# Seven quarter products in place of eight in the MLPs' second products

### What is the reference?

```python
def sq_relu_mlp(h, w_up, w_down):
    return jnp.square(jax.nn.relu(h @ w_up)) @ w_down
...
        x = x + sq_relu_mlp(rmsnorm(x, norm2[l]), w_up[l], w_down[l])
        if l == N_A_LAYERS - 1:
            cmp_new, slc_new, win_new = shared_kv_rows(x, kv_norm, w_kv, ks_norm, kw_norm)
...
```

### Which lines change?

The down product of a slice is a matrix product of 512 hidden features by 1,024 outputs. It is now done for each of four pairs of output chunks as a 2 x 2 block product: output chunks (2 rows) by halves of 544 tokens (2 columns), with the 512 hidden features as two halves of 256. In Winograd's form of Strassen's scheme this takes seven products of blocks (256 hidden features by 128 outputs by 544 tokens) in place of eight. A block product is 2 chunks of hidden features x 3 split passes x 2 matmuls of 128 x 272, 12 matmuls; a slice has 28 of them where it had 8 tiles of 36 matmuls of 128 x 364. The up tiles stay.

The operands now are sums and differences of quarters. GpSimd makes the 4 sums of weight quarters of each pair (128 x 256 each), VectorE the 4 differences of hidden quarters of each half (128 x 544 each); each of the seven operands is then split into high and low by ScalarE and VectorE. The products have four PSUM slots of two banks in turn. Every product is added to x by VectorE (128 x 544); the first three of each seven belong to two quarters of the result, and are also copied by ScalarE into the space of the hidden tile and added to another quarter of x by GpSimd. During an MLP x therefore holds sums of quarters: GpSimd converts it at the start (8 operations of 128 x 544), and VectorE converts it back in the last slice. The order of the last slice's chunks, the sums of squares for the stage after the first MLP (ScalarE and GpSimd in place of GpSimd alone), the places of several tiles and the packing of the down weights follow from it.

```diff
-MLP_M = 12
+HT = (TP + TS) // 2
+QT = HT // 2
+PRODUCTS = 7
+TERMS = 4 * PRODUCTS
+MLP_M = 4 + TERMS
+FINAL_ORDER = (1, 0, 3, 2, 5, 4, 7, 6)
...
+def x_quarter(st, pair, row, col):
+    return st.x[:, 2 * pair + row, col * HT:(col + 1) * HT]
+def term_target(i):
+    return ((1, 1), (1, 1), (1, 1), (1, 1), (0, 0), (1, 0), (0, 1))[i]
...
+def a_part(st, slot, i):
+    raw = [st.raw[:, slot, n * 256:(n + 1) * 256] for n in range(4)]
+    return (raw[0], st.s1[:, :], raw[2], st.s2[:, :], raw[1], raw[3], raw[1])[i]
...
+def b_part(st, p, i):
+    a, b = st.r[:, 2 * p, :], st.r[:, 2 * p + 1, :]
+    return (a[:, 0:HT], st.t1[:, :], a[:, HT:2 * HT], st.t2[:, :], b[:, 0:HT], st.t1[:, :], b[:, HT:2 * HT])[i]
...
+def term_copy(st, i):
+    return (st.r[:, 2, 0:HT], st.r[:, 2, HT:2 * HT], st.r[:, 3, 0:HT])[i]
...
+def pe_mlp(pe, st, u0, m0, n0, stage, norm):
+    def product(s, j, i):
+        m, first = s * MLP_M + m0, j == 0
+        term = j * PRODUCTS + i
+        if i < PRODUCTS - 1:
+            pe.wait_ge(st.c_lo, s * 24 + (24 * n0 + 6 * j + i + 1))
+        else:
+            pe.wait_ge(st.w_split, s * MLP_U + (u0 + 4 + j + 1))
+        if first and i == 0:
+            pe.wait_ge(st.acc_free, s * MLP_M + (m0 + 3))
+        elif first and i < 4:
+            pe.wait_ge(st.acc_free, s * MLP_M + (m0 + 4))
+        else:
+            pe.wait_ge(st.acc_free, s * MLP_M + (m0 + 4 + term - 3))
+        if i >= 4:
+            pe.wait_ge(st.copied, s * 12 + (12 * n0 + 3 * j + i - 3))
+        for k in range(2):
+            if first:
+                pe.wait_ge(st.b_lo, s * 2 * PRODUCTS + (2 * PRODUCTS * n0 + PRODUCTS * k + i + 1))
+            for n_pass, (w, h) in enumerate(((st.chi, st.bh[i]), (st.chi, st.bl[i]), (st.clo, st.bh[i]))):
+                for n in range(2):
+                    ins = pe.matmul(st.terms[term % 4][:, n, :], w[:, i, k * P:(k + 1) * P],
+                                    h[:, k, n * QT:(n + 1) * QT], start=(k == 0 and n_pass == 0),
+                                    stop=(k == 1 and n_pass == 2))
+        ins.then_inc(st.acc_ready, 1)
 
     def body(s, first):
         for j in range(4):
-            pe_unit(pe, st, s * MLP_U + (u0 + j), s * MLP_M + (m0 + j), j % 2, stage if first and j == 0 else None)
+            pe_unit(pe, st, s * MLP_U + (u0 + j), s * MLP_M + (m0 + j), j % 2, stage if first and j == 0 else None,
+                    x=(st.mhi, st.mlo), lag=1 if first or j >= 2 else 2)
             if first and j == 0:
                 pe_sumsq(pe, st, norm)
-        for j in range(4, 8):
-            pe.wait_ge(st.w_split, s * MLP_U + (u0 + j + 1))
-            for half in range(2):
-                m = 4 + (j - 4) * 2 + half
-                pe.wait_ge(st.acc_free, s * MLP_M + (m0 + m - 1))
-                k_wait = (lambda k: pe.wait_ge(st.hid_ready, s * 4 + (h0 + k + 1))) if m == 4 else None
-                pe_tile(pe, st, st.hidhi, st.hidlo, 4, lambda k: k * 256 + half * P, m % 2, j % 2, k_wait)
+        for j in range(4):
+            for i in range(PRODUCTS):
+                product(s, j, i)
...
+    def square(s, j):
+        r = st.r[:, j, :]
+        if j < 3:
+            act.wait_ge(st.acc_free, s * MLP_M + (m0 + j + 1))
+            act.activation(r[:, 0:2 * HT], r[:, 0:2 * HT], ACT.Square).then_inc(st.sq_ready, 1)
+            return
+        act.wait_ge(st.r_half, s + (n0 + 1))
+        act.activation(r[:, HT:2 * HT], r[:, HT:2 * HT], ACT.Square).then_inc(st.sq_ready, 1)
+        act.wait_ge(st.acc_free, s * MLP_M + (m0 + 4))
+        act.activation(r[:, 0:HT], r[:, 0:HT], ACT.Square).then_inc(st.sq_ready, 1)
+    def hidden(s, p, i):
+        if i in (0, 4, 6):
+            act.wait_ge(st.sq_ready, s * 5 + (5 * n0 + (2 * p + 1 if i == 0 else 2 + 3 * p)))
+        else:
+            act.wait_ge(st.t_sum, s * 8 + (8 * n0 + 4 * p + {1: 1, 2: 2, 3: 3, 5: 4}[i]))
+        act.activation(st.bh[i][:, p, :], b_part(st, p, i), ACT.Copy).then_inc(st.b_hi, 1)
+    def weights(s, j, i):
+        u, slot = s * MLP_U + (u0 + 4 + j), j % 2
+        if j:
+            act.wait_ge(st.acc_ready, s * MLP_M + (m0 + 4 + PRODUCTS * (j - 1) + i + 1))
+        else:
+            act.wait_ge(st.acc_ready, s * MLP_M + (m0 + (3 if i < 4 else 4)))
+        if i in (0, 4, 5):
+            act.wait_ge(st.w_raw[slot], (u - slot) * 8 + 16)
+        else:
+            act.wait_ge(st.s_sum, s * 16 + (16 * n0 + 4 * j + {1: 1, 2: 2, 3: 3, 6: 4}[i]))
+        act.activation(st.chi[:, i, :], a_part(st, slot, i), ACT.Copy).then_inc(
+            st.c_hi if i < PRODUCTS - 1 else st.w_hi, 1)
+    def copy(s, j, i):
+        term = j * PRODUCTS + i
+        act.wait_ge(st.acc_free, s * MLP_M + (m0 + 4 + term + 1))
+        if j:
+            act.wait_ge(st.added, s * 12 + (12 * n0 + 3 * (j - 1) + i + 1))
+        else:
+            act.wait_ge(st.b_lo, s * 2 * PRODUCTS + (2 * PRODUCTS * n0 + PRODUCTS + 1 + 2 * i))
+        act.activation(term_copy(st, i).rearrange("p (n t) -> p n t", t=QT), st.terms[term % 4], ACT.Copy).then_inc(
+            st.copied, 1)
...
+        u, m = s * MLP_U + u0, s * MLP_M + m0
+        act_split_w(act, st, s * MLP_U + (u0 + 1), 1, s * MLP_M + m0)
+        if first:
+            act_split_w(act, st, s * MLP_U + (u0 + 2), 0, s * MLP_M + (m0 + 1))
+            act_root(act, st, norm)
+        square(s, 0)
+        hidden(s, 0, 0)
+        if not first:
+            act_split_w(act, st, s * MLP_U + (u0 + 2), 0, s * MLP_M + (m0 + 1))
+        hidden(s, 0, 1)
+        square(s, 1)
+        act_split_w(act, st, s * MLP_U + (u0 + 3), 1, s * MLP_M + (m0 + 2))
+        for i in range(2, PRODUCTS):
+            hidden(s, 0, i)
+        square(s, 2)
+        hidden(s, 1, 0)
+        for i in range(4):
+            weights(s, 0, i)
+        hidden(s, 1, 1)
+        square(s, 3)
+        hidden(s, 1, 2)
+        hidden(s, 1, 3)
+        copy(s, 0, 0)
+        weights(s, 0, 4)
+        hidden(s, 1, 4)
+        copy(s, 0, 1)
+        hidden(s, 1, 5)
+        weights(s, 0, 5)
+        hidden(s, 1, 6)
+        weights(s, 0, 6)
+        copy(s, 0, 2)
+        for j in range(4):
+            for i in range(PRODUCTS):
+                if j < 3:
+                    weights(s, j + 1, i)
+                elif not last and i == 3:
+                    act_split_w(act, st, s * MLP_U + (u0 + MLP_U), 0, s * MLP_M + (m0 + MLP_M - 3))
+                if j and i < 3:
+                    copy(s, j, i)
+                if j == 3 and last and rows_next:
+                    act.wait_ge(st.acc_ready, s * MLP_M + (m0 + 4 + TERMS - PRODUCTS + i + 1))
...
+    def relu(s, j):
+        dve.wait_ge(st.acc_ready, s * MLP_M + (m0 + j + 1))
+        r, acc, rs = three(st.r[:, j, :]), st.acc[:, 3 * (j % 2):3 * (j % 2) + 3, 0:PIECE], three(st.rs)
+        if j == 3:
+            dve.scalar_tensor_tensor(out=r[:, 1:3, :], in0=acc[:, 1:3, :], scalar=0.0, in1=rs[:, 1:3, :],
+                                     op0=ALU.max, op1=ALU.mult).then_inc(st.r_half, 1)
+            r, acc, rs = r[:, 0:1, :], acc[:, 0:1, :], rs[:, 0:1, :]
+        dve.scalar_tensor_tensor(out=r, in0=acc, scalar=0.0, in1=rs, op0=ALU.max, op1=ALU.mult).then_inc(
+            st.acc_free, 1)
+    def differences(s, p, which):
+        b11, t1, b12, t2, b21, _, b22 = (b_part(st, p, i) for i in range(PRODUCTS))
+        count = s * 8 + (8 * n0 + 4 * p)
+        if which == 1:
+            dve.wait_ge(st.sq_ready, s * 5 + (5 * n0 + 2 * p + 1))
+            dve.tensor_tensor(t1, b12, b11, ALU.subtract).then_inc(st.t_sum, 1)
+        elif which == 2:
+            dve.wait_ge(st.sq_ready, s * 5 + (5 * n0 + 2 + 2 * p))
+            dve.wait_ge(st.t_sum, s * 8 + (8 * n0 + 4 * p + 1))
+            dve.tensor_tensor(b12, b22, b12, ALU.subtract).then_inc(st.t_sum, 1)
+            dve.tensor_tensor(t2, b22, t1, ALU.subtract).then_inc(st.t_sum, 1)
+        else:
+            dve.wait_ge(st.sq_ready, s * 5 + (5 * n0 + 2 + 3 * p))
+            dve.wait_ge(st.t_sum, s * 8 + (8 * n0 + 4 * p + 3))
+            dve.wait_ge(st.b_lo, s * 2 * PRODUCTS + (2 * PRODUCTS * n0 + PRODUCTS * p + 2))
+            dve.tensor_tensor(t1, t2, b21, ALU.subtract).then_inc(st.t_sum, 1)
+    def hidden(s, p, i):
+        dve.wait_ge(st.b_hi, s * 2 * PRODUCTS + (2 * PRODUCTS * n0 + PRODUCTS * p + i + 1))
+        dve.tensor_tensor(st.bl[i][:, p, :], b_part(st, p, i), st.bh[i][:, p, :].bitcast(F32),
+                          ALU.subtract).then_inc(st.b_lo, 1)
+    def weights(s, j, i):
+        if i < PRODUCTS - 1:
+            dve.wait_ge(st.c_hi, s * 24 + (24 * n0 + 6 * j + i + 1))
+        else:
+            dve.wait_ge(st.w_hi, s * MLP_U + (u0 + 4 + j + 1))
+        dve.tensor_tensor(st.clo[:, i, :], a_part(st, j % 2, i), st.chi[:, i, :].bitcast(F32),
+                          ALU.subtract).then_inc(st.c_lo if i < PRODUCTS - 1 else st.w_split, 1)
+    def add(s, first, j, i):
+        term = j * PRODUCTS + i
+        dve.wait_ge(st.acc_ready, s * MLP_M + (m0 + 4 + term + 1))
```

(206 more changed lines are left out.)

93 lines of the change are left out of this document (59 added, 34 removed).

### Where does the old version spend its time?

One profiled execution on the slowest core, in us unless ns is written; L12 is line 12 of the kernel. 1 busy time (PEld: TensorE's weight loads), 2 busy tenths in 40 slices (PEclk: granted clock), 3 DMA queues, 4 the chain that ended last, 5 costly groups with the idle time before them and its releaser, 6 DMA issues.

```text
span 3158.3 us, 46434 instructions
## 1 busy us (share of the span) xinstructions
PE 2982.3 (94%) x18907; PEld 2850.5 (90%) x18907; DVE 1366.5 (43%) x1988; ACT 883.8 (28%) x1659; POOL 472.1 (15%) x428
## 2 busy tenths in 40 slices
PE   7999999999999999998888888888899999999999
PEld 7999999999999998998777677775799999999999
DVE  6233343232323343457566677673625232332233
ACT  3000121111111122333366555563503111111111
POOL 3121320000000023000244333332240000000000
PEclk9999999999999999999789999998999999999999
DMA  3111111111111113310100000003121111111112
GB/s 117 47 47 40 40 40 41 47 46 41 40 46 40 46 41 105 123 57 30 53 1 1 1 1 1 1 21 89 60 71 41 41 45 41 46 40 46 40 46 77
DMA packets 52714, 141.96 MB, mean 45 GB/s; under 512 B 8618, under 2 KB 23850, under 8 KB 51242
## 3 DMA queue, kind: packets, MB, share of 16 engines
q1 hardware_dynamic: 52586, 140.22, 14.0%
HBM read 125.53 MB, written 18.73 MB: 46 GB/s over the span
## 4 chain that ended last, share of the span: by engine, by line
PE 81%; DVE 9%; ACT 5%; issue 3%; POOL 1%; DMA 0%; SPq 0%; ACTq 0%; DVEq 0%; POOLq 0%
PE acc L114 61%; PE acc L544 7%; PE aux L1229 3%; PE acc L1170 3%; DVE nmax L1646 2%; ACT p L1355 2%; DVE pt_l L1297 2%; ACT pt_h L1304 1%; DVE hlo L175 1%; PE acc L1135 1%; PE aux L1244 1%; POOL p L1426 1%; PE acc L1136 1%; PE aux L1180 1%; DVE hidlo L448 1%
## 5 line engine op out<-in xcount | busy, mean ns | idle before, releaser
L114 PE MATMUL acc<-hhi,whi 128*128 128x364 f32 x2496 | 556.6, 332 | 35.0 <-DVE hlo L175 17.0
L114 PE MATMUL acc<-hlo,whi 128*128 128x364 f32 x2496 | 555.9, 331 | 0.0
L114 PE MATMUL acc<-hhi,wlo 128*128 128x364 f32 x2496 | 555.7, 331 | 0.0
L114 PEld LDWEIGHTS acc<-hhi,whi 128*128 128x128 f32 x2496 | 437.1, 190 | 40.0 <-issue 18.0
L96 ACT ACTIVATE whi<-raw 128x1024 fp32r<-128x1024 f32 x168 | 177.2, 1055 | 1007.7 <-PE acc L114 998.3
L114 PEld LDWEIGHTS acc<-hhi,wlo 128*128 128x128 f32 x2496 | 438.3, 190 | 0.0
L114 PEld LDWEIGHTS acc<-hlo,whi 128*128 128x128 f32 x2496 | 437.4, 190 | 0.0
L458 DVE TENSOR_TENSOR x<-acc,x 128x1092 f32<-128x1092 f32 x128 | 165.8, 1295 | 461.6 <-PE acc L114 461.6
L114 PE MATMUL acc<-hidhi,whi 128*128 128x364 f32 x1536 | 343.5, 332 | 6.5 <-DVE hidlo L448 6.5
L114 PE MATMUL acc<-hidlo,whi 128*128 128x364 f32 x1536 | 340.1, 330 | 0.0
L114 PE MATMUL acc<-hidhi,wlo 128*128 128x364 f32 x1536 | 339.0, 328 | 0.0
(11 more groups left out here) (207 smaller groups left out, 3994.9 us busy)
## 6 DMA issues: line engine op xcount, KB each, us to landing
raw<-in_w_units_dram SPq DMA_DIRECT2D x168, 512.0 KB, 3.6
rraw<-in_w_rows_dram SPq DMA_DIRECT2D x9, 1024.0 KB, 5.1
x<-in_xT_dram SPq DMA_DIRECT2D x8, 546.0 KB, 7.8
x_spill<-x SPq DMA_DIRECT2D x1, 4368.0 KB, 18.1
x<-x_spill SPq DMA_DIRECT2D x8, 546.0 KB, 5.6
out_yT_dram<-x SPq DMA_DIRECT2D x8, 546.0 KB
cc<-in_cmp_pool_dram SPq DMA_DIRECT2D x16, 256.0 KB, 2.9
out_s_win_dram<-in_cache_win_dram SPq DMA_DIRECT2D x1, 3968.0 KB
```

Of the source, the lines that this page charges most:

```text
L114: ins = pe.matmul(st.acc[:, 3 * m_set + n, 0:PIECE], w[:, slot, c:c + P], h[:, k, n * PIECE:(n + 1) * PIECE], start=(k == 0 and n_pass == ...
```

### What were the times without the change?

| what | value |
|---|---|
| median of 3 runs | 3170.23 us (3165.74 to 3171.97) |
| the profiled execution | 3160.05 us, span 3158.3 us |
| mean granted TensorE clock | 0.969 |
| PE busy | 2982.3 us (94%) |
| DVE busy | 1366.5 us (43%) |
| ACT busy | 883.8 us (28%) |
| POOL busy | 472.1 us (15%) |
| PE on the acc tiles of L114, share of the chain that ended last | 61% |

### Faster or slower?

The edit cost 2.4% of the run time.

The median rose from 3171.0 to 3246.3 us (4 runs each): ratio 1.024, 95% interval 1.0222 to 1.0257. The forecast was 3156 us. The profiled execution of after has a span of 3245.3 us, 87.0 us more than that of before, a little more than the 75 us between the medians.

What follows compares the result with a forecast made beforehand. The prediction took PE to run almost without a gap in the MLP slices: 102 us saved on down products less 88 us idle in the turns, 14 us won, median about 3156 us, between 3105 and 3208.

Steps and rivals of the forecast that it cites:

- What PE saves: Down products of a slice: 28 x 12 matmuls at 0.125 us take 41.9 us, 6.4 us less per slice, 102 us in all.
- The chain in program order: From up tiles to products: VectorE and ScalarE work delays product 7 to 16 us from 10.5, 88 us in all.
- GpSimd slows VectorE "by a little": GpSimd keeps up with 7 operations a pair but slows VectorE's SBUF-only operations a little; no size given.
- The way to the other side: GpSimd's work stretches the chain, the turn costs 8 us rather than 5.5, time about 3196 us; chance of slower 0.38.
- Later pairs of output chunks run at PE's pace: After a slice's first pair, PE sets the pace: VectorE needs 1.1 us of each 1.5 us product.
- The sum: Over 16 slices, 102 us saved on PE less 88 us idle in the turns leaves 14 us, giving about 3156 us.
- A rival, that PE's clock is the cause: Halved TensorE clock in the turn costs the time; keeping PE busy there would give about 3216 us; no chance stated.

### Why was the prediction wrong?

Main cause: in each of the 16 slices PE loses 10.0 us in the turn, where the up tiles give way to the products, more than the 6.7 us by which the products relieve it (28 products take 42.1 us of PE's time, the eight down tiles took 48.8 us with their small gaps); and the last slice of the first MLP loses some 26 us more. Of the 10.0 us, 4.4 us are VectorE's operations being held up by GpSimd's, 5.6 us the chain over VectorE and ScalarE as it stands in the program. With GpSimd's sums of weight quarters and additions of products cut to 8 columns in 14 of the slices the kernel took 3176.1 instead of 3246.3 us; with ten operations of the chain cut too, 3120.5 us.

- **What PE saves: right.** The forecast took 0.125 us for a matmul of 272 columns, between 0.117 us at 256 and 0.168 us at 364, and 41.9 us for the 28 products. Measured: 0.125 us and 42.1 us, where the eight down tiles took 48.3 us.
- **The chain in program order: right in size.** It was counted, operation by operation, at 5.5 us of idle time a slice, with the eighth product starting about 16 us after the last up tile. Without GpSimd's work that product started 16.1 us after the first, and the products took 47.7 us, 5.6 us over 42.1. One detail was off: the prediction has a difference of hidden quarters ahead of each of three late products, and the kernel makes one, ahead of the middle one. Cutting ten operations of that chain to 8 columns (the high and low parts of three hidden operands, one difference, three copies) took 4.0 us of it away.
- **GpSimd slows VectorE "by a little": the step that failed.** The forecast's sum gave this no term; it cost 4.4 us a slice, 70 us over 16. (The run with this work cut also gained 70 us, but from 14 slices: 62 us in their turns, the rest mostly in the last slice of the first MLP, whose products fell from 78.1 to 68.0 us.) In the turn VectorE's chain has seven operations with both inputs in SBUF while GpSimd works; each was 0.5 to 1.0 us longer than alone, because it ended only after GpSimd's running operation had ended: a low part of 256 elements took 0.94 to 1.4 us instead of 0.42. Nothing in the turn waited for a result of GpSimd; only the operations got longer. The four sums of 256 elements did as much harm (2.1 us) as the three additions of 544 (2.2 us). The profile before had the sign: a low part of 1,092 elements took 1791 ns in the last slice of the first MLP, beside GpSimd's sums of squares, and 1297 ns in the slices, where GpSimd is idle; the addition from PSUM took 1287 ns in that last slice and 1295 ns over all slices.

```profile
L173 DVE TENSOR_TENSOR hlo<-x,hhi 128x1092 fp32r<-128x1092 f32 x8 | 14.3, 1791 | 8.3 <-ACT hhi L162 8.3
L448 DVE TENSOR_TENSOR hidlo<-r,hidhi 128x1092 fp32r<-128x1092 f32 x64 | 83.0, 1297 | 143.4 <-ACT hidhi L413 143.4
```

  The Trainium skill states the rule in "SBUF — State Buffer", section "Who interferes with whom": a VectorE instruction with two SBUF inputs contends with a GpSimd instruction that reads SBUF, and one with at most one SBUF input, outside the modes that use both pairs of ports, does not; issue order decides who is blocked. The trace agrees: the low parts of 256 elements took 655 ns with GpSimd's work and 452 ns with most of it cut, the additions from PSUM 714 and 720 ns; and in the turn of the second slice, where one difference of VectorE's started before GpSimd's operation, it kept its 0.71 us and GpSimd's took 1.07 instead of 0.74 us.
- **The way to the other side was the right one, priced too low.** As the strongest way to be wrong the prediction named GpSimd's work stretching the chain, with a turn of 8 us and a time of 3196 us; the turn was 10.0 us, and the time, 3246 us, lies above the stated range of 3105 to 3208 us.
- **Later pairs of output chunks run at PE's pace: right in the ordinary slices, wrong in one.** In the ordinary slices the last 20 products followed each other every 1.504 us. In the first MLP's last slice VectorE also converts x back and splits it for the next stage, and GpSimd adds squares in operations of 2.5 us; its products took 78.1 instead of 52.0 us. The forecast had nothing for it. With GpSimd's additions of squares on 8 columns the stage took 67.5 us: 10.6 us were waits for them. The cause of the other 15.5 us is open: with GpSimd's sums and additions of products cut instead, the stage took 68.0 us, a gain of 10.1 us where the turn accounts for 4.4, and no run cut the further work on VectorE and ScalarE.
- **The sum.** The forecast had 102 us less 88 us, 14 us won. With what was measured it is 16 x 6.2 us (48.3 less 42.1), 99 us, won, 16 x 10.0 us, 160 us, lost in the turns, and 26 us lost in the one slice, less about 9 us of small gaps ahead of the down tiles before (16 x 0.55): 78 us lost, against 75 us between the medians.

A rival, that PE's clock is the cause, fell. The granted clock is at 0.50 for some microseconds in every turn (4 us of the second slice are shown below), but with some products repeated, so that PE was kept busy through the turn at a clock of 1.00, the time was 3245.1 us.

### What carries over to other kernels?

Where the saving is on an engine that is already fed just in time, count the hand-over between the two stages operation by operation, with the other engines' work laid beside it: 28 products saved 6.2 us, and one hand-over of dependent short operations cost 10.0 us. Work given to GpSimd is not free because GpSimd is idle: look whether VectorE's operations of the same moment read two operands from SBUF, and if they are on the chain that feeds TensorE, add the rest of a GpSimd operation to each. Look at the first and the last round of a loop by themselves; one slice with extra work lost 30 of the 87 us by which the two profiled executions differ.

### What did the runs show of the hardware that was not expected?

The granted clock of TensorE fell to its lower level (0.50, of 2.4 GHz) within a turn with gaps of 1.5, 0.5 and 3.5 us in it, and came back within the second product after the last gap (its rows go from 0.66 to 0.42 us at 594.2 us); the windows of after (us, busy us of PE, PEld, DVE, ACT and POOL, granted clock, DMA share, GB/s):

```profile
584.00:588.00 4.00, 1.42 (x10) 0.97 (x8) 2.69 (x3) 2.32 (x5) 1.97 (x3) 0.94 0.01 4
588.00:592.00 4.00, 2.59 (x11) 2.59 (x12) 3.78 (x5) 0.11 (x1) 2.78 (x3) 0.50 0.00 0
592.00:596.00 4.00, 3.43 (x18) 2.90 (x17) 3.15 (x6) 2.35 (x7) 1.35 (x1) 0.71 0.41 131
596.00:600.00 4.00, 4.00 (x34) 4.00 (x34) 4.00 (x9) 1.00 (x3) 2.94 (x4) 1.00 0.00 0
```

With the same products repeated in the gaps it stayed at 1.00. Two products at the lower clock looked like a cost of 2 us a slice and were none: with the clock at 1.00 PE waited 1.5 us for a copy by ScalarE and 1.2 us for an addition by VectorE in their place.
